# The diagonal mask of the prompt's attention: from products into the scores to selects on the sigmoids

## The chip, the cores and the metric

The kernel runs on one core of one Trainium2 chip. The metric is device time in microseconds (us) of one execution. Three runs of the kernel before the change took 953.34, 955.45 and 955.79 us; their median is 955.45.

## The reference

One layer of a streaming encoder runs for a prompt of 512 rows and for 8 samples of 16 rows, all float32 with 1024 channels. A combined projection `w_in` gives queries, keys and values of 8 heads of 64, the inputs of a short convolution, and two gates. The two branches are merged, go through `w_out`, and are followed by a mixture of 16 experts and an embedding gate.

The change lies in the prompt's attention, which is "stick-breaking" and strictly causal:

```python
z = jnp.einsum('bqhd,bkhd->bhqk', q, k) * (HEAD_DIM ** -0.5)
mask = k_pos[None, :] < q_pos[:, None]
log_keep = jnp.where(mask, jax.nn.log_sigmoid(-z), 0.0)
after = lax.cumsum(log_keep, axis=3, reverse=True) - log_keep
a = jnp.where(mask, jnp.exp(jax.nn.log_sigmoid(z) + after), 0.0)
```

In other words a weight is sigmoid(z) times the product of sigmoid(-z) over all later keys. Where the mask is false, sigmoid(-z) counts as 1 and sigmoid(z) as 0.

## The kernel before

The engines run five programs written out by hand, which meet at semaphores; each engine works through its own list in order. A large product is made of three products of split operands (`three`, L449 to L453): a float32 value is written as a high part (`hh`, `whi`) and a low part (`hl`, `wlo`). ScalarE makes the high part of a weight tile (`split_hi`, L403), VectorE the low part (`split_lo`, L407), and SyncE loads a new weight tile (L383, L390) when the low part of the tile before it in the same slot is done.

The change concerns the stage from about 110 to 245 us. There the attention of the prompt runs in 16 steps, between the products of the convolution's inputs. Step n takes a pair of heads and one block of 128 queries; block i has (i+1)*128 keys, so i runs 0, 1, 2, 3 for each of four pairs. A step passes through these places:

- `scores` (L1804) on TensorE: two products of queries and keys (L1815) into two banks, and then two products of an identity with a constant matrix (`identb`, `diagmask`, L1818) added on the diagonal block. The constant is 0 below the diagonal and -1e30 on and above it.
- `step_sigmoids` (L894) on ScalarE: sigmoid(-z) of both heads into `pkeep`, then sigmoid(z) of both into `pbeta` (all L904), each counted on the semaphore `s_sg`. It waits for the product of the step before.
- `step_weights` (L1316) on VectorE: a scan from the right over each head's `pkeep` (L1322), then the product of `pbeta` with it (recorded as L1159), counted on `s_am`.
- `turned` (L1822) on TensorE: transposes of the weights (L1828), waiting for `s_am`.
- `weights_scalar` (L912) and `weights_vector` (L1333): the two copies `aT` out of the banks. `scores` of step n waits for the copies of step n-2.
- `values` (L1831) on TensorE: the products with the values (L1841). The first of a pair of heads waits for `al` of the pair before.

On TensorE the scores of step n are followed by one half of a convolution product (`conv_half`, 24 products), the turning of step n-1, in some steps a second half, and the values of step n-2. ScalarE and VectorE do the convolution's elementwise work between the parts of the steps (`conv_scalar`, `conv_vector`, `conv` at L1274 and L1276).

GpSimd is no part of a step. Ahead of the stage it stores the keys and values, then issues 16 transfers of 512 KB that fill the DRAM tensor `moe_rows` with zeros (L727 and L728), for the expert stage at 547 us. After them it waits for the convolution's inputs and packs their last rows into `cpk` (L731 to L734).

Of the kernel before, what the change touches and what calls it, by code (L numbers as in the profile page):

```python
# [33 lines left out]
KW = W // P  # L34
# [12 lines left out]
MASKED = -1.0e30  # L47
# [11 lines left out]
F_CC = 3 * NT  # L59
# [51 lines left out]
def program(nc, I, O):  # L111
    ctx = ExitStack()
    with ctx:

        base = 16512
# [11 lines left out]
        def sb(name, shape, dt=F32):  # L127
            t = at(name, shape, dt, cursor[0])
            cursor[0] += size(shape, dt)
            return t  # L130
# [14 lines left out]
                return out if len(out) > 1 else out[0]  # L145

        ident = sb("ident", [P, P])
        identb = sb("identb", [P, P], BF16)
        diagmask = sb("diagmask", [P, P], BF16)
        before = sb("before", [P, P], BF16)  # L150
        onesb = sb("onesb", [P, P], BF16)
        ones1 = sb("ones1", [P, 1])
# [16 lines left out]
        cpk = sb("cpk", [P, KW, 2 + 2 * B])  # L169
# [48 lines left out]
        qT, kT = QK.lay(("qT", [P, KW, T], F32), ("kT", [P, KW, T], F32))  # L218
# [6 lines left out]
        up, us = TAIL.lay(("up", [P, KW, 2 + TP], F32), ("us", [P, KW, B, 2 + TS], F32))  # L225
# [3 lines left out]
        pkeep, pbeta, aT = XR.lay(("pkeep", [P, 2 * TP], F32), ("pbeta", [P, 2, 2 * TP], F32), ("aT", [P, 2, 2, TP], F32))  # L229
# [36 lines left out]
        def sem(name):  # L266
            return ctx.enter_context(nc.semaphore(name))
# [4 lines left out]
        s_made = sem("constants_made")  # L272
# [6 lines left out]
        s_free = sem("banks_read")  # L279
# [16 lines left out]
        s_cpk = sem("last_inputs_packed")  # L296
        s_ncvo = sem("conv_state_stored")
        s_zero = sem("rows_zeroed")
        s_z = sem("scores")
        s_sg = sem("prompt_sigmoids")  # L300
        s_ps = sem("prompt_keep_products")
        s_am = sem("weights_masked")
        s_turn = sem("weights_transposed")
# [119 lines left out]
        STEPS = [(p, i) for p in range(HP) for i in range(KB)]  # L423
        NSTEP = len(STEPS)
        PAIR = bank[3]

        def step_bank(n, r):

            return bank[4 + 2 * (n % 2) + r]

        def keys_of(n):

            return (STEPS[n][1] + 1) * P
# [207 lines left out]
        @block.gpsimd  # L641
        def _(pool):
            pl_ = nc.gpsimd
            for tile, value in ((ident, 0.0), (identb, 0.0), (diagmask, 0.0), (before, 1.0), (onesb, 1.0), (ones1, 1.0),
                                (mhalf, -0.5), (zero, 0.0), (spread, 0.0), (newmask, 0.0), (earlier, 1.0)):
                pl_.memset(tile[:], value).then_inc(s_made, 1)
            pl_.iota(eidx[:], pattern=[[1, NE]], base=0, channel_multiplier=0,
# [4 lines left out]
                     allow_small_or_imprecise_dtypes=True).then_inc(s_made, 1)  # L652
            pl_.iota(nowhere[:], pattern=[[P, 2], [2 * P, NT]], base=NOWHERE, channel_multiplier=1,
                     allow_small_or_imprecise_dtypes=True).then_inc(s_made, 1)
            pool.wait_ge(s_made, 15)
            pl_.affine_select(out=earlier[:], in_=earlier[:], compare_op=ALU.is_gt, fill=0.0, base=0,
                              pattern=[[1, 4], [-1, 4]], channel_multiplier=0).then_inc(s_made, 1)
            pl_.affine_select(out=ident[:], in_=ident[:], compare_op=ALU.not_equal, fill=1.0, base=0,
                              pattern=[[-1, P]], channel_multiplier=1).then_inc(s_made, 1)
            pl_.affine_select(out=identb[:], in_=identb[:], compare_op=ALU.not_equal, fill=1.0, base=0,  # L660
                              pattern=[[-1, P]], channel_multiplier=1).then_inc(s_made, 1)
            pl_.affine_select(out=diagmask[:], in_=diagmask[:], compare_op=ALU.is_gt, fill=MASKED, base=0,
                              pattern=[[-1, P]], channel_multiplier=1).then_inc(s_made, 1)
            pl_.affine_select(out=before[:], in_=before[:], compare_op=ALU.is_gt, fill=0.0, base=0,
                              pattern=[[1, P]], channel_multiplier=-1).then_inc(s_made, 1)
            pl_.affine_select(out=spread[:], in_=spread[:], compare_op=ALU.not_equal, fill=1.0, base=0,
                              pattern=[[0, H], [-1, TS]], channel_multiplier=1).then_inc(s_made, 1)
            pl_.affine_select(out=newmask[:], in_=newmask[:], compare_op=ALU.is_gt, fill=MASKED, base=0,
                              pattern=[[-1, TS]], channel_multiplier=1).then_inc(s_made, 1)
# [58 lines left out]
                pool.dma_start(Xd[bass.ds(e * C, C), :].rearrange("r (a b) -> r a b", b=P),  # L728
                               zero[:, None, :].to_broadcast([P, D // P, P])).then_inc(s_zero, 16)

            pool.wait_ge(s_free, F_CC + 4 * KW)  # L731
            pl_.tensor_copy(cpk[:, :, 0:2], up[:, :, TP:TP + 2]).then_inc(s_cpk, 1)
            for j in range(KW):
                pl_.tensor_copy(cpk[:, j, 2:].rearrange("p (b s) -> p b s", s=2), us[:, j, :, TS:TS + 2]).then_inc(s_cpk, 1)  # L734
            pool.wait_ge(s_trf, G_CONV + 1)
            pool.dma_start(O[4].rearrange("o b j c -> (o b j) c"), ncv[0:2]).then_inc(s_ncvo, 16)
            pool.dma_start(O[7].rearrange("o b j c -> (o b j) c"), ncv[2:]).then_inc(s_ncvo, 16)
# [409 lines left out]
        def _(dve):  # L1147
# [133 lines left out]
            def conv_vector(k):  # L1281

                c, j, h = CONV[k]
                bk = conv_bank(k)
                if c:
                    dve.wait_ge(s_mm, Unit(U_CC + KW * c + j).half(h))
                if c == 1 and h == 0:
                    if j == 0:
                        dve.wait_ge(s_free, F_CC + 2 * KW)
                        dve.wait_ge(s_made, 23)  # L1290
                        dve.wait_ge(s_const, 16 * 9)
                    tt(up[:, j, 2:2 + HALF], bk[:, 0:HALF], ccT[:, j, 0:HALF], ALU.mult).then_inc(s_free, 1)
                elif c == 1:
                    tt(up[:, j, 2 + HALF:2 + TP], bk[:, 0:TP - HALF], ccT[:, j, HALF:TP], ALU.mult)
                    tt(us[:, j, :, 2:2 + TS], bk[:, TP - HALF:HALF].rearrange("p (b s) -> p b s", b=B),
                       ccT[:, j, TP:T].rearrange("p (b s) -> p b s", b=B), ALU.mult).then_inc(s_free, 1)
                elif c == 2:
                    tt(ccT[:, j, half_rows(h)], bk[:, 0:HALF], yc[:, j, half_rows(h)], ALU.mult).then_inc(s_free, 1)
# [17 lines left out]
            def step_weights(n):  # L1316

                nk = keys_of(n)
                for r in range(2):
                    dve.wait_ge(s_sg, 4 * n + 1 + r)  # L1320
                    part_ = pkeep[:, r * nk:(r + 1) * nk][:, ::-1]
                    ve.tensor_tensor_scan(part_, part_, part_, 1.0, ALU.mult, ALU.bypass).then_inc(s_ps, 1)  # L1322
                dve.wait_ge(s_ps, 2 * n + 2)
                dve.wait_ge(s_sg, 4 * n + 4)
                b_ = pbeta[:, n % 2, 0:2 * nk - 1]
                tt(b_, b_, pkeep[:, 1:2 * nk], ALU.mult).then_inc(s_am, 1)

# [83 lines left out]
            for r in range(2):  # L1411
                rows = slice(r * HD, (r + 1) * HD)
# [120 lines left out]
            for k in range(2):  # L1533
                ins = ve.tensor_scalar(ok[:, k], order_[:], float(k), None, ALU.is_equal)
            link(ins)
            for k in range(2):
                ins = tt(Mk[:, k].rearrange("p t (g j) -> p t g j", g=NG), og[:, :, :, None].to_broadcast([P, NT, NG, EG]),
                         ok[:, k, :, None, :].to_broadcast([P, NT, NG, EG]), ALU.mult)
# [95 lines left out]
            with dve.If(over > 0):  # L1634
                ve.memset(gmax[:], 0.0).then_inc(s_o_dve, 3)
                with dve.Fori(0, NE * OV_TILES) as o:
                    dve.wait_ge(s_o_pe, 14 * o + 1)
                    for half in range(2):
                        ins = ve.tensor_copy(oxT[:, 4 * half:4 * half + 4],
                                             bank[4 + half][:, :].rearrange("p (k t) -> p k t", k=4))  # L1640
# [54 lines left out]
        def _(pe):  # L1695
# [73 lines left out]
                for half in range(2):  # L1769
                    tr_rows(G_X + 2 * t + half, hn[:, t % 2, half * W:(half + 1) * W])  # L1770

            pe.wait_ge(s_made, 22)
            x_rows(0)

            def x_between(t, i):
# [28 lines left out]
            def scores(n):  # L1804

                p, i = STEPS[n]
                if n == 0:
                    pe.wait_ge(s_free, F_CC)
                    pe.wait_ge(s_trf, G_CONV)
                if n >= 2:  # L1810
                    pe.wait_ge(s_ta, n - 1)
                    pe.wait_ge(s_tv, n - 1)
                for r in range(2):
                    rows = slice(r * HD, (r + 1) * HD)
                    pe.matmul(step_bank(n, r)[:, 0:keys_of(n)], qT[rows, p, i * P:(i + 1) * P], kT[rows, p, 0:keys_of(n)],  # L1815
                              start=True, stop=False, skip_group_check=True)
                for r in range(2):
                    ins = pe.matmul(step_bank(n, r)[:, i * P:(i + 1) * P], identb[:, :], diagmask[:, :],  # L1818
                                    start=False, stop=True, skip_group_check=True)
                ins.then_inc(s_z, 1)  # L1820

            def turned(n):  # L1822
# [100 lines left out]
            for j in range(KW):  # L1923
                ins = pe.transpose(bank[0][0:2 + 2 * B, j * P:(j + 1) * P], cpk[:, j], ident[:, :])
# [182 lines left out]
            with pe.If(over > 0):  # L2107
                with pe.Fori(0, NE * OV_TILES) as o:
# [57 lines left out]
```

## Time and profile before

| What | us |
|---|---|
| three runs: lowest, median, highest | 953.34, 955.45, 955.79 |
| profiled execution, first to last instruction (the profile gives no other time of it) | 953.1 |
| TensorE busy (matmul) | 879.9 |
| VectorE busy | 590.8 |
| ScalarE busy | 449.5 |
| GpSimd busy | 110.3 |

The profiled execution's span is 2.35 us below the median of the runs. The busy times are sums over the whole span; the engines work beside each other. In the trace PE is TensorE and PEld its weight loads, DVE is VectorE, ACT is ScalarE, POOL is GpSimd, and SPq the instructions that SyncE issues. A letter q behind an engine stands for its queue of issues. A number such as L1818 is a line of the kernel. "x15" behind a row means that fifteen instructions of one kind, without a gap between them, are shown as one. In brackets stands how long the engine had been idle, and what ended that.

### The profile page before, as it was taken

How to read it: one execution, taken by the hardware profiler on the slowest of the kernel's cores; microseconds unless marked ns; L12 is line 12 of the kernel's file. 1: busy time of each engine (PE TensorE's matmuls, PEld its weight loads, DVE VectorE, ACT ScalarE, POOL GpSimd, SP SyncE). 2: the span in 40 equal slices, each digit the busy share in tenths (PEclk: the TensorE clock that was granted, in tenths of full speed). 3: DMA queues.
4: the chain of work that ended last, by engine and by line, in shares of the span. 5: the costliest groups of instructions: out<-in, count | busy, mean ns of one | idle time of the engine just before them, and what ended most of it. 6: DMA issues, size and time to landing. Idle time of an engine off the chain costs nothing.

```text
span 953.1 us, 14708 instructions
## 1 busy us (share of the span) xinstructions
PE 879.9 (92%) x5287; PEld 758.1 (80%) x5287; DVE 590.8 (62%) x757; ACT 449.5 (47%) x652; POOL 110.3 (12%) x169
## 2 busy tenths in 40 slices
PE   5999999899899999999999989999999999982898
PEld 3878888788799998999878877888777777761786
DVE  5476356865434353233434676999888988984752
ACT  5412444333333333222421456888788878873431
POOL 3435620000000000000000040000000000004300
PEclk9999999999999999999999998999999999996799
DMA  8024793120455664533200779999999999996311
GB/s 312 1 89 132 221 293 110 34 78 12 129 163 177 193 183 133 199 97 107 88 23 1 243 288 376 391 394 392 391 394 391 392 392 393 391 389 247 101 45 56
DMA packets 121651, 201.10 MB, mean 211 GB/s; under 512 B 6670, under 2 KB 44206, under 8 KB 121600
## 3 DMA queue, kind: packets, MB, share of 16 engines
q1 hardware_dynamic: 112960, 170.32, 51.3%
q0 software_dynamic: 8640, 30.09, 9.3%
q8 instruction: 34, 0.56, 0.2%
q14 instruction: 17, 0.14, 0.0%
HBM read 173.08 MB, written 27.30 MB: 210 GB/s over the span
## 4 chain that ended last, share of the span: by engine, by line
PE 59%; DMA 12%; SPq 9%; DVE 8%; issue 6%; POOL 3%; ACT 3%; DVEq 0%; POOLq 0%; ACTq 0%
PE bank L451 17%; PE bank L453 16%; PE bank L452 16%; DMA raw<-in_w_exp_down 9%; SPq L383 8%; DVE wlo L407 2%; PE bank L1701 2%; ACT whi L403 2%; PE bank L1868 1%; PE bank L1815 1%; PE bank L1910 1%; DVE qn L1159 1%; DMA moe_rows<-h,slotm 1%; POOL moe_rows L753 1%; PE bank L1884 1%
## 5 line engine op out<-in xcount | busy, mean ns | idle before, releaser
L407 DVE TENSOR_TENSOR wlo<-raw,whi 128x1024 fp32r<-128x1024 f32 (+1 forms) x266 | 313.2, 1194 | 129.1 <-ACT whi L403 119.2
L403 ACT ACTIVATE whi<-raw 128x1024 fp32r<-128x1024 f32 (+1 forms) x266 | 273.4, 1035 | 170.5 <-PE bank L453 120.6
L451 PE MATMUL bank<-hh,whi 128*128 128x320 f32 x448 | 142.8, 319 | 0.0
L452 PE MATMUL bank<-hh,wlo 128*128 128x320 f32 x448 | 138.9, 310 | 0.0
L453 PE MATMUL bank<-hl,whi 128*128 128x320 f32 x448 | 138.8, 310 | 0.0
L451 PE MATMUL bank<-whi,hh 128*128 128x512 f32 x280 | 113.5, 405 | 8.8 <-DVE hl L1159 6.5
L453 PE MATMUL bank<-wlo,hh 128*128 128x512 f32 x280 | 110.7, 395 | 0.0
L451 PE MATMUL bank<-whi,xh 128*128 128x512 f32 x256 | 103.3, 404 | 7.9 <-DVE wlo L407 6.4
L452 PE MATMUL bank<-whi,hl 128*128 128x512 f32 x280 | 110.4, 394 | 0.0
L453 PE MATMUL bank<-wlo,xh 128*128 128x512 f32 x256 | 100.7, 393 | 0.0
L452 PE MATMUL bank<-whi,xl 128*128 128x512 f32 x256 | 100.5, 393 | 0.0
L451 PEld LDWEIGHTS bank<-hh,whi 128*128 128x128 f32 x448 | 84.8, 189 | 0.3 <-issue 0.3
L452 PEld LDWEIGHTS bank<-hh,wlo 128*128 128x128 f32 x448 | 84.8, 189 | 0.0
L453 PEld LDWEIGHTS bank<-hl,whi 128*128 128x128 f32 x448 | 84.4, 188 | 0.0
L451 PEld LDWEIGHTS bank<-whi,hh 128*128 128x128 f32 x280 | 53.5, 191 | 20.5 <-DVE hl L1159 7.7
L451 PEld LDWEIGHTS bank<-whi,xh 128*128 128x128 f32 x256 | 48.5, 190 | 21.8 <-DVE wlo L407 9.5
L453 PEld LDWEIGHTS bank<-wlo,hh 128*128 128x128 f32 x280 | 53.3, 190 | 11.5
L452 PEld LDWEIGHTS bank<-whi,hl 128*128 128x128 f32 x280 | 53.6, 191 | 10.2
L966 ACT ACTIVATE sg<-bank 128x320 f32<-128x320 f32 x32 | 14.0, 437 | 98.2 <-PE bank L453 98.2
L453 PEld LDWEIGHTS bank<-wlo,xh 128*128 128x128 f32 x256 | 48.5, 190 | 10.5
L452 PEld LDWEIGHTS bank<-whi,xl 128*128 128x128 f32 x256 | 48.7, 190 | 9.4
L451 PE MATMUL bank<-whi,mh 128*128 128x512 f32 x128 | 52.1, 407 | 3.0 <-DVE ml L1159 3.0
(251 smaller groups left out, 1295.5 us busy)
## 6 DMA issues: line engine op xcount, KB each, us to landing
raw<-in_w_exp_gate SPq DMA_DIRECT2D x64, 512.0 KB, 12.0
raw<-in_w_exp_up SPq DMA_DIRECT2D x64, 512.0 KB, 11.8
raw<-in_w_exp_down SPq DMA_DIRECT2D x64, 512.0 KB, 12.5
raw<-in_w_in SPq DMA_DIRECT2D x40, 512.0 KB, 6.3
moe_rows<-zero POOLq DMA_DIRECT2D x16, 512.0 KB, 13.1
kc<-in_cache_k SPq DMA_DIRECT2D x16, 512.0 KB, 5.1
vc<-in_cache_v SPq DMA_DIRECT2D x8, 1024.0 KB, 5.2
moe_out<-y POOLq DMA_DIRECT2D x16, 512.0 KB, 6.6
```

The source lines that it names most:

```text
L383: sp.dma_start(raws[u.raw], src).then_inc(s_raw[u.raw], 16)
L403: nc.scalar.activation(part(whi[:, u.slot], short), part(raws[u.raw], short), ACT.Copy).then_inc(s_hi, 1)
L407: nc.vector.tensor_tensor(out=part(wlo[:, u.slot], short), in0=part(raws[u.raw], short), in1=part(whi[:, u.slot], short).bitcast(F32), op= ...
L451: pe.matmul(out, a_hi, b_hi, start=first, stop=False, skip_group_check=True)
L452: pe.matmul(out, a_lo, b_hi, start=False, stop=False, skip_group_check=True)
L453: return pe.matmul(out, a_hi, b_lo, start=False, stop=last, skip_group_check=True)
L753: pool.indirect_dma_start(out=Xd[:, :], out_offset=bass.IndirectOffsetOnAxis(ap=slots[:, k, t:t + 1], axis=0), in_=h2[:, t, :], in_offset= ...
L966: sc.activation(sg[:, half_rows(h)], bank[5 + h][:, 0:HALF], ACT.Sigmoid).then_inc(s_gate, 1)
L1159: return ve.tensor_tensor(out=out, in0=a, in1=b, op=op)
L1701: ins = pe.transpose(out, src, idn)
L1815: pe.matmul(step_bank(n, r)[:, 0:keys_of(n)], qT[rows, p, i * P:(i + 1) * P], kT[rows, p, 0:keys_of(n)], start=True, stop=False, skip_grou ...
L1868: ins = pe.transpose(bank[kb][:, hp * P:(hp + 1) * P], kc[:, 2 * i + kb, hp * P:(hp + 1) * P], ident[:, :])
```

## The change

The constants `identb` and `diagmask` and the products with them go. The scores are left unmasked. Instead GpSimd writes into the diagonal block of the sigmoids, for both heads in one instruction: 1 into `pkeep` and 0 into `pbeta` wherever the key is not before the query. Two new semaphores, `s_km` and `s_bm`, count these masks. The first scan of a step waits for the mask of `pkeep` (which waits for both heads' sigmoids), the product for the mask of `pbeta`. The packing of `cpk` moves behind the masks of step 12.

```diff
@@ constants
-        identb = sb("identb", [P, P], BF16)
-        diagmask = sb("diagmask", [P, P], BF16)
...
+        s_km = sem("prompt_keep_masked")
+        s_bm = sem("prompt_beta_masked")
@@ GpSimd, behind the loop that fills moe_rows
-            pool.wait_ge(s_free, F_CC + 4 * KW)
-            pl_.tensor_copy(cpk[:, :, 0:2], up[:, :, TP:TP + 2]).then_inc(s_cpk, 1)
...
+            def diagonal(tile, n):
+
+                p, i = STEPS[n]
+                return tile.rearrange("p (r k) -> p r k", r=2)[:, :, i * P:(i + 1) * P]
+
+            def step_masked(n):
+
+                nk = keys_of(n)
+                for tile, fill, ready, done in ((pkeep[:, 0:2 * nk], 1.0, 4 * n + 2, s_km),
+                                                (pbeta[:, n % 2, 0:2 * nk], 0.0, 4 * n + 4, s_bm)):
+                    pool.wait_ge(s_sg, ready)
+                    pl_.affine_select(out=diagonal(tile, n), in_=diagonal(tile, n), compare_op=ALU.is_gt, fill=fill, base=0,
+                                      pattern=[[0, 2], [-1, P]], channel_multiplier=1).then_inc(done, 1)
+
+            for n in range(NSTEP):
+                step_masked(n)
+                if n == 12:
+                    pool.wait_ge(s_free, F_CC + 4 * KW)
+                    pl_.tensor_copy(cpk[:, :, 0:2], up[:, :, TP:TP + 2]).then_inc(s_cpk, 1)
...
@@ VectorE, step_weights
+                dve.wait_ge(s_km, n + 1)
                 for r in range(2):
-                    dve.wait_ge(s_sg, 4 * n + 1 + r)
                     part_ = pkeep[:, r * nk:(r + 1) * nk][:, ::-1]
                     ve.tensor_tensor_scan(part_, part_, part_, 1.0, ALU.mult, ALU.bypass).then_inc(s_ps, 1)
                 dve.wait_ge(s_ps, 2 * n + 2)
-                dve.wait_ge(s_sg, 4 * n + 4)
+                dve.wait_ge(s_bm, n + 1)
@@ TensorE, scores
-                              start=True, stop=False, skip_group_check=True)
-                for r in range(2):
-                    ins = pe.matmul(step_bank(n, r)[:, i * P:(i + 1) * P], identb[:, :], diagmask[:, :],
-                                    start=False, stop=True, skip_group_check=True)
+                    ins = pe.matmul(step_bank(n, r)[:, 0:keys_of(n)], qT[rows, p, i * P:(i + 1) * P],
+                                    kT[rows, p, 0:keys_of(n)], start=True, stop=True, skip_group_check=True)
                 ins.then_inc(s_z, 1)
```

On GpSimd, before the change, the list from the stores of the values to the packing of `cpk` reads so (the fill stands in a loop of 16 rounds, so its row is there once):

```order
L726 DMA out<-v 128x512 [waits banks_read] x5
L727 UNCONDITIONAL_BRANCH
L727 ISA
L728 DMA moe_rows<-zero 1024x1x128
L727 REGISTER_ALU
L727 COMPARE_AND_BRANCH
L732 COPY cpk<-up 128x4x2 [waits banks_read]
```

After it, the same place reads so (`prompt_sigmoids` is `s_sg`; the line numbers are those of the changed kernel):

```order
L722 DMA out<-v 128x512 [waits banks_read] x5
L723 UNCONDITIONAL_BRANCH
L723 ISA
L724 DMA moe_rows<-zero 1024x1x128
L723 REGISTER_ALU
L723 COMPARE_AND_BRANCH
L738 AFFINE_SELECT pkeep<-pkeep 128x256 [waits prompt_sigmoids]
L738 AFFINE_SELECT pbeta<-pbeta 128x256 [waits prompt_sigmoids]
L738 AFFINE_SELECT pkeep<-pkeep 128x2x128 [waits prompt_sigmoids]
```

The masks of all steps stand behind the loop of fills, and the packing of `cpk` behind 26 of them.

On VectorE, before the change, the first two steps of the stage read so (the scan is listed as SCALAR_TENSOR_TENSOR):

```order
L407 TENSOR_TENSOR wlo<-raw,whi 128x1024 [waits weights_hi]
L1322 SCALAR_TENSOR_TENSOR pkeep<-pkeep 128x128 [waits prompt_sigmoids] x2
L1159 TENSOR_TENSOR pbeta<-pbeta,pkeep 128x255 [waits prompt_sigmoids,prompt_keep_products]
L1322 SCALAR_TENSOR_TENSOR pkeep<-pkeep 128x256 [waits prompt_sigmoids] x2
L1159 TENSOR_TENSOR pbeta<-pbeta,pkeep 128x511 [waits prompt_sigmoids,prompt_keep_products]
L1333 COPY aT<-bank 128x128 [waits weights_transposed]
```

After it (`prompt_keep_masked` is `s_km`, `prompt_beta_masked` is `s_bm`):

```order
L407 TENSOR_TENSOR wlo<-raw,whi 128x1024 [waits weights_hi]
L1336 SCALAR_TENSOR_TENSOR pkeep<-pkeep 128x128 [waits prompt_keep_masked]
L1336 SCALAR_TENSOR_TENSOR pkeep<-pkeep 128x128
L1173 TENSOR_TENSOR pbeta<-pbeta,pkeep 128x255 [waits prompt_beta_masked,prompt_keep_products]
L1336 SCALAR_TENSOR_TENSOR pkeep<-pkeep 128x256 [waits prompt_keep_masked]
L1336 SCALAR_TENSOR_TENSOR pkeep<-pkeep 128x256
L1173 TENSOR_TENSOR pbeta<-pbeta,pkeep 128x511 [waits prompt_beta_masked,prompt_keep_products]
L1347 COPY aT<-bank 128x128 [waits weights_transposed]
```

No instruction has changed its place on VectorE; what each step waits for has.

## Rows read from the trace of the kernel before

**Rows 1.** The page: its first line, and busy time of each engine.
```profile
span 953.1 us, 14708 instructions
PE 879.9 (92%) x5287; PEld 758.1 (80%) x5287; DVE 590.8 (62%) x757; ACT 449.5 (47%) x652; POOL 110.3 (12%) x169
```
**Rows 2.** GpSimd in order of time: start, length, instruction, idle time before.
```profile
111.21 13.24 POOL L728 DMA_DIRECT2D moe_rows<-zero  x15 [0.21 <-issue]
146.27 0.84 POOL L728 DMA_DIRECT2D moe_rows<-zero  x1 [21.82 <-issue]
198.07 0.19 POOL L732 COPY cpk<-up 128x8 f32<-128x8 f32 x1 [50.96 <-DVE us L1159]
```
**Rows 3.** The fills' tile, from 124 to 130 us (the fifteenth): lengths, starts, landing.
```profile
L728 POOL DMA_DIRECT2D moe_rows<-zero x1: 976/976/976, 123.5 to 123.5; - x1
DMA to landing us min/median/max: 22.2/22.2/22.2
```
**Rows 4.** One stretch: length, POOL on the fills, clock, share of transfer engines, GB/s.
```profile
124.00:142.00 18.00, 0.45 (x1) 1.00 1.02 296
```
**Rows 5.** VectorE in order of time, from 112.5 to 119.5 us.
```profile
112.74 0.74 DVE L1322 TENSOR_TENSOR_SCAN pkeep<-pkeep 128x128 f32<-128x128 f32 x2 [0.36 <-ACT pkeep L904]
113.51 0.42 DVE L1159 TENSOR_TENSOR pbeta<-pbeta,pkeep 128x255 f32<-128x255 f32 x1
115.81 1.27 DVE L1322 TENSOR_TENSOR_SCAN pkeep<-pkeep 128x256 f32<-128x256 f32 x2 [1.87 <-ACT pkeep L904]
117.12 0.69 DVE L1159 TENSOR_TENSOR pbeta<-pbeta,pkeep 128x511 f32<-128x511 f32 x1
119.18 0.29 DVE L1333 COPY aT<-bank 128x128 f32<-128x128 f32 x1 [1.37 <-PE bank L1828]
```
**Rows 6.** TensorE in order of time, from 114 to 121 us.
```profile
115.07 0.29 PE L1818 MATMUL bank<-diagmask,identb 128*128 128x128 bf16 x2
115.17 0.39 PE L451 MATMUL bank<-hh,whi 128*128 128x320 f32 x1
...
118.76 0.38 PE L1828 MATMUL bank<-ident,pbeta 128*128 128x128 f32 x2
120.56 0.92 PE L1815 MATMUL bank<-kT,qT 64*128 64x384 f32 x4 [1.42 <-ACT aT L912]
```
**Rows 7.** SyncE's issues in order of time: first and last of three.
```profile
121.63 0.37 SPq L390 DMA_DIRECT2D raw<-in_w_in  x1
...
141.32 0.37 SPq L390 DMA_DIRECT2D raw<-in_w_in  x1
```
**Rows 8.** GpSimd by line and shape: count, busy us, mean ns, idle before.
```profile
L658 POOL TENSOR_SCALAR_AFFINE_SELECT ident<-ident 128x128 f32<-128x128 f32 x1 | 0.3, 282 | 0.0
...
L668 POOL TENSOR_SCALAR_AFFINE_SELECT newmask<-newmask 128x16 bf16<-128x16 bf16 x1 | 0.2, 189 | 0.0
```
**Rows 9.** The tile cpk: length in ns (least, median, most), first and last start.
```profile
L734 POOL COPY cpk<-us x4: 197/327/1199, 198.2 to 199.6; 128x16 f32<-128x16 f32 x4
```
**Rows 10.** ScalarE in order of time: the first sigmoids of step 1.
```profile
115.40 0.66 ACT L904 ACTIVATE pkeep<-bank 128x256 f32<-128x256 f32 x2 [0.41 <-PE bank L1818]
```
**Rows 11.** Stretches: length, busy PE, PEld, DVE, ACT, POOL, clock, transfer share, GB/s.
```profile
887.00:893.00 6.00, 5.71 (x17) 4.75 (x18) 5.06 (x6) 1.63 (x3) 1.80 (x3) 0.50 0.58 180
...
572.50:579.40 6.90, 5.43 (x16) 4.39 (x17) 1.38 (x2) 1.66 (x3) 0.00 (x0) 0.51 1.01 351
```
**Rows 12.** TensorE by line and shape, from 110 to 246 us: the diagonal products.
```profile
L1818 PE MATMUL bank<-diagmask,identb 128*128 128x128 bf16 x32 | 4.7, 230 | 0.0
```
**Rows 13.** TensorE's waits, from 110 to 246 us: total us, times, longest.
```profile
PE bank L1841 <- DVE al L1159: 2.2, 1, 2.2
PE bank L1815 <- DVE aT L1333: 1.1, 1, 1.1
```
**Rows 14.** The chain that ended last, at step 14's scans: start, length.
```profile
215.72 1.82 DVE pkeep L1322 x2
```
**Rows 15.** SyncE's waits over the whole span: total us, times, longest.
```profile
SPq L575 <- DVE h L1164: 52.2, 1, 52.2
```

More of the change, by code:

```diff
@@ L643, in _ @@
             pl_ = nc.gpsimd
-            for tile, value in ((ident, 0.0), (identb, 0.0), (diagmask, 0.0), (before, 1.0), (onesb, 1.0), (ones1, 1.0),
+            for tile, value in ((ident, 0.0), (before, 1.0), (onesb, 1.0), (ones1, 1.0),
                                 (mhalf, -0.5), (zero, 0.0), (spread, 0.0), (newmask, 0.0), (earlier, 1.0)):
@@ L654, in _ @@
                      allow_small_or_imprecise_dtypes=True).then_inc(s_made, 1)
-            pool.wait_ge(s_made, 15)
+            pool.wait_ge(s_made, 13)
             pl_.affine_select(out=earlier[:], in_=earlier[:], compare_op=ALU.is_gt, fill=0.0, base=0,
@@ L658, in _ @@
             pl_.affine_select(out=ident[:], in_=ident[:], compare_op=ALU.not_equal, fill=1.0, base=0,
[L659 to L662, printed above, removed]
                               pattern=[[-1, P]], channel_multiplier=1).then_inc(s_made, 1)
@@ L729, in _ @@
                                zero[:, None, :].to_broadcast([P, D // P, P])).then_inc(s_zero, 16)
-            pool.wait_ge(s_free, F_CC + 4 * KW)
-            pl_.tensor_copy(cpk[:, :, 0:2], up[:, :, TP:TP + 2]).then_inc(s_cpk, 1)
-            for j in range(KW):
-                pl_.tensor_copy(cpk[:, j, 2:].rearrange("p (b s) -> p b s", s=2), us[:, j, :, TS:TS + 2]).then_inc(s_cpk, 1)
+            def diagonal(tile, n):
[13 more added lines that the diff above has]
+                    pl_.tensor_copy(cpk[:, :, 0:2], up[:, :, TP:TP + 2]).then_inc(s_cpk, 1)
+                    for j in range(KW):
+                        pl_.tensor_copy(cpk[:, j, 2:].rearrange("p (b s) -> p b s", s=2), us[:, j, :, TS:TS + 2]
+                                        ).then_inc(s_cpk, 1)
             pool.wait_ge(s_trf, G_CONV + 1)
@@ L1289, in conv_vector @@
                         dve.wait_ge(s_free, F_CC + 2 * KW)
-                        dve.wait_ge(s_made, 23)
+                        dve.wait_ge(s_made, 19)
                         dve.wait_ge(s_const, 16 * 9)
@@ L1770, in x_rows @@
                     tr_rows(G_X + 2 * t + half, hn[:, t % 2, half * W:(half + 1) * W])
-            pe.wait_ge(s_made, 22)
+            pe.wait_ge(s_made, 18)
             x_rows(0)
@@ L1814, in scores @@
                     rows = slice(r * HD, (r + 1) * HD)
-                    pe.matmul(step_bank(n, r)[:, 0:keys_of(n)], qT[rows, p, i * P:(i + 1) * P], kT[rows, p, 0:keys_of(n)],
-                              start=True, stop=False, skip_group_check=True)
-                for r in range(2):
-                    ins = pe.matmul(step_bank(n, r)[:, i * P:(i + 1) * P], identb[:, :], diagmask[:, :],
-                                    start=False, stop=True, skip_group_check=True)
+                    ins = pe.matmul(step_bank(n, r)[:, 0:keys_of(n)], qT[rows, p, i * P:(i + 1) * P],
+                                    kT[rows, p, 0:keys_of(n)], start=True, stop=True, skip_group_check=True)
                 ins.then_inc(s_z, 1)
```

## The prediction

> **What bounds the kernel now.** I read the page's span and busy line first. The reader is to see that TensorE is busy for nearly all of the span, so an idle stretch of it in the middle is likely to cost its full length [rows 1]. Then I read GpSimd's own order of time around the attention stage, because the change gives that engine work in a chain where it had none [rows 2]. From 111.21 us it issues the sixteen transfers that fill moe_rows with zeros. Fifteen go out in 13.24 us; the sixteenth starts only at 146.27, after 21.82 us in which the engine is held. Nothing else stands on GpSimd until the copies at 198.07, so before the change the hold costs nothing.
>
> What ends it: the fifteenth fill started at 123.5 and landed 22.2 us later, at 145.7 [rows 3]; the sixteenth starts half a microsecond after. In that time the transfer engines are full, at 296 GB/s [rows 4]. So the hold is paced by the transfers.
>
> The attention steps run in this stretch. Step 0's sigmoids, scans and product are over by 113.9 [rows 5], long before TensorE wants them at 118.76, where it turns step 0's weights without a wait; it waits only at 120.56, for ScalarE's copy aT [rows 6].
>
> **The front, which decides.** In the changed program the masks of step 0 stand on GpSimd behind all sixteen fills. VectorE's first scan waits for the mask of pkeep, the product for the mask of pbeta, TensorE's turning of step 0 for that product. So TensorE stops at 118.7, after two conv halves, until GpSimd is free and the chain has run.
>
> Queued behind the waiting scan on VectorE are step 1's scans, the copy aT of step 0 and every low-part split; behind the missing product on ScalarE the sigmoids of step 1. SyncE's loads wait for the splits. The three issued from 121.63 to 141.32 will therefore not run beside the fills [rows 7]; they are 512 KB each, the first two 1.05 MB. At 296 GB/s they are worth 3.5 us, with all three 5.3. I take 3.7: the sixteenth fill starts at 142.6, and after its own 0.84 us GpSimd is free at 143.4. The bounds are 141.8 (5.3 us saved) and 147.1 (nothing saved).
>
> A mask over two blocks of 128x128 is not in the trace. The nearest row is a select over 128x128 f32 at 0.28 us [rows 8]; the price lies between that and its double, 0.56, and I take 0.4, below the middle, since an eighth of the elements (128x16) still costs 0.19.
>
> The two engines also hold each other up: four equal copies on GpSimd took 0.197 us at the least and 1.199 at the most [rows 9], the longest beside a split of VectorE. So I let the mask of pbeta and a scan run one after the other; if they ran together, 0.4 us would go from each of the two steps below.
>
> The Trainium skill, "SBUF — State Buffer", section "Who interferes with whom", says that a VectorE instruction with two SBUF inputs and a GpSimd instruction that reads SBUF exclude each other for a whole instruction. The copies agree with it; by that rule the front is as I sum it, without it 0.8 us shorter.
>
> From 143.4: two masks 0.8, two scans 0.74, product 0.42 [rows 5], hand-overs 0.1: TensorE turns step 0 at 145.5, not 118.76. Then step 1, which before ran under the conv half: sigmoids 0.66 [rows 10], mask 0.4, scans 1.27, the other mask between them 0.4, product 0.69, and VectorE's copy aT of step 0, 0.29, behind them. With hand-overs that is 3.9 us, so the scores of step 2 start at 149.4 instead of 120.56: **28.8 us late**. Bounds: 25.9 (free at 141.8, masks at 0.28, nothing held up) and 33.2 (free at 147.1, masks at 0.56).
>
> **The clock.** After an idle stretch the granted clock is half for a while. From 887 to 893 TensorE is busy for 5.71 us at 0.50, after 18 us of idleness; from 572.5 to 579.4 for 5.43 us at 0.51 [rows 11]. The same work at the upper level takes half, so such a return costs 2.7 to 2.9 us. Here the idleness is 27 us with a short piece of work at 145.5. I take 2.7 and, since two rows are few, half of it less and more as bounds, 1.4 and 4.1 (an estimate).
>
> **The steps after that.** Thirty-two diagonal products go. Their busy time is 4.7 us [rows 12], but they overlap with what stands beside them: between the start of a pair and the start of the conv product behind it lie 0.10 us (115.07 and 115.17 [rows 6]). Sixteen pairs give 1.6 us; the bound is 4.7.
>
> Each step gains a detour of the second sigmoid, a mask and the second mask, about 1.2 us. What hides it: in most steps VectorE waits for TensorE's conv half between the product and the copy aT, and ScalarE's copy comes still later. Without that cover it costs its 1.2 us. It is gone in step 14, where the chain that ended last runs through the scans at 215.72 [rows 14]: 1.2. Steps 8 and 10 are bound by VectorE's conv work, which the masks hold up: TensorE waits there 1.1 us for aT and 2.2 for al [rows 13]. I take 0.6 each, between 0 and the two masks' 0.8. Together 2.4, between 0 and 5 (steps 9, 12 and 13 losing theirs too). Against the 1.6 saved that is +0.8, from -4.7 to +3.4.
>
> The two memsets and two selects less at the start are hidden by the first loads. The cpk copies go behind step 12's masks, still some 35 us before their use. Behind the attention stage I find nothing that gives time back: SyncE waits 52.2 us for the normed rows h before the first expert weights [rows 15], so the expert stage starts as much later as the stage before ends.
>
> **The sum**: 28.8 + 2.7 + 0.8 = 32.3 us on a profiled span of 953.1, so a span of 985.4. The median of the three runs is 955.45, 2.35 over that span; with that the time is 987.7, and with the lowest run, 953.34, it is 985.6. I forecast 987.
>
> **Rivals.**
> - *Every step pays.* If the cover in the steps is thinner than I read it, the fifteen steps behind the first pay 1.2 us each, 18 instead of 2.4: 1003. For it speaks that the idle times of VectorE before its copies aT are only 1 to 2 us; against it that in the whole stage TensorE waits on VectorE only in steps 8 and 10 [rows 13]. 8%.
> - *The hold is not there.* The reason of the 21.82 us is named by no row ("issue"). If the sixteenth fill goes straight behind the fifteenth, GpSimd is free at 125.3 and the same chain starts step 2's scores at 131.3: 10.7 late, with the clock and the steps 14.2, so 970. Against it: the sixteenth starts right after the fifteenth's landing. 6%.
> - *Not slower.* If the fills' spans on GpSimd are only the time of its queue and a mask can run among them, step 0's product is ready before TensorE reaches it. That decides when the mask of pkeep starts before 116.6 (118.76 less 2.1). Then only the products' saving is left, 1.6 to 4.7, and the masks hide: about 952. Against it: the engine runs its instructions in order, and in the whole of 111 to 124 it shows fills back to back [rows 2]. 4%.
> - That the change doesn't do what it says I leave no share: in the changed order the products are gone and the masks stand before the scans.
>
> **How the numbers follow.** 82% for the forecast, 8, 6 and 4 for the rivals. About 0.3%, 2.9 us, is what a measurement of this kernel can tell from no change. The third rival lies around that edge, so 0.02 faster and 0.02 within; all else is slower, 0.96. The forecast's bounds are 25.9 + 1.4 - 4.7 = 22.6 and 33.2 + 4.1 + 3.4 = 40.7 over 955.45: 978 to 996. I give 977 to 996 and leave both slower rivals out.
>
> **What would show it.** In the changed profile GpSimd's first mask should start at 142 to 147, just behind the sixteenth fill. TensorE should show one idle stretch of about 27 us ending with the turning of step 0, and a second of about 3.5 us before the scores of step 2, with the clock at half around them. SyncE's three loads should come behind it. Step 14's scans should start about 0.9 us later after their sigmoids. From 250 us on everything should be as before, 32 us later. I am wrong if the first mask starts before 130, if TensorE idles in most steps, or if the later stages are shorter than before.

## The result, and the profile after the change

The changed kernel took 989.63 us, the median of five runs (988.12 to 990.87). The kernel before took 955.79 beside it (five runs, 953.34 to 956.52). The ratio is 1.0362, with a 95% interval from 1.0349 to 1.0376. It is slower, by 34 us; forecast were 987, in a range from 977 to 996.

The profiled run took 988.82 us. These are the first line of its page, the busy times of the engines (which answer to [rows 1]) and the granted clock in 40 slices.

```profile
span 987.1 us, 14686 instructions
PE 883.0 (89%) x5255; PEld 759.3 (77%) x5255; DVE 593.5 (60%) x757; ACT 449.9 (46%) x652; POOL 129.9 (13%) x197
...
PEclk9999958999999999999999998999999999996799
```

The span is 34.0 us longer, while TensorE is busy for 3 us more than before. So it has not more to do; it stands idle. The clock line falls in its sixth and seventh slice, around 123 to 173 us, where that of the kernel before shows 9.

GpSimd in order of time shows where the wait comes from. It answers to [rows 2]; the columns are start, length, instruction, and in brackets the idle time before it and what ended that.

```profile
111.98 13.22 POOL L724 DMA_DIRECT2D moe_rows<-zero  x15 [0.20 <-issue]
145.99 0.85 POOL L724 DMA_DIRECT2D moe_rows<-zero  x1 [20.78 <-issue]
146.77 0.50 POOL L738 TENSOR_SCALAR_AFFINE_SELECT pkeep<-pkeep 128x256 f32<-128x256 f32 x1
147.13 0.49 POOL L738 TENSOR_SCALAR_AFFINE_SELECT pbeta<-pbeta 128x256 f32<-128x256 f32 x1
149.58 0.41 POOL L738 TENSOR_SCALAR_AFFINE_SELECT pkeep<-pkeep 128x256 f32<-128x256 f32 x1 [1.95 <-ACT pkeep L918]
150.06 0.86 POOL L738 TENSOR_SCALAR_AFFINE_SELECT pbeta<-pbeta 128x256 f32<-128x256 f32 x1
```

The hold before the sixteenth fill is still there, 20.78 us instead of 21.82. The fifteenth fill's row and its landing, as [rows 3]:

```profile
L724 POOL DMA_DIRECT2D moe_rows<-zero x1: 978/978/978, 124.2 to 124.2; - x1
...
DMA to landing us min/median/max: 21.2/21.2/21.2
```

It lands at 145.4, and again the sixteenth starts half a microsecond later. The two masks of step 0 follow right behind that fill. The last row of GpSimd's is a mask that ran beside two scans of VectorE: 0.86 us, where the same shape in the row above took 0.41.

VectorE in order of time answers to [rows 5].

```profile
147.30 0.93 DVE L1336 TENSOR_TENSOR_SCAN pkeep<-pkeep 128x128 f32<-128x128 f32 x2 [34.15 <-POOL pkeep L738]
148.26 0.42 DVE L1173 TENSOR_TENSOR pbeta<-pbeta,pkeep 128x255 f32<-128x255 f32 x1
150.02 1.44 DVE L1336 TENSOR_TENSOR_SCAN pkeep<-pkeep 128x256 f32<-128x256 f32 x2 [1.34 <-POOL pkeep L738]
151.49 0.69 DVE L1173 TENSOR_TENSOR pbeta<-pbeta,pkeep 128x511 f32<-128x511 f32 x1
152.10 0.28 DVE L1347 COPY aT<-bank 128x128 f32<-128x128 f32 x1
```

It stood idle for 34.15 us, until the mask. The copy aT of step 0 comes last, behind all of step 1. TensorE then (answering to [rows 6]) turns step 0 at 148.74 and starts the scores of step 2 at 152.53:

```profile
148.74 0.69 PE L1839 MATMUL bank<-ident,pbeta 128*128 128x128 f32 x2 [29.20 <-DVE pbeta L1173]
152.53 1.65 PE L1829 MATMUL bank<-kT,qT 64*128 64x384 f32 x4 [3.10 <-DVE aT L1347]
```

TensorE's waits from 110 to 285 us answer to [rows 13]; the columns are the total, the number of times and the longest. One wait of 29.2 us outweighs everything else.

```profile
PE bank L1839 <- DVE pbeta L1173: 29.2, 1, 29.2
PE bank L1829 <- DVE aT L1347: 4.8, 4, 3.1
PE bank L1852 <- DVE al L1173: 3.5, 2, 2.5
```

The chain of waits names the same thing from the other side. These are its pieces from 124.5 to 147.7 us: start, length, what ran or "issue", where the engine waited for nothing that the profile shows.

```profile
124.54 21.43 issue
...
146.15 0.62 issue
146.77 0.51 POOL pkeep L738
147.30 0.38 DVE pkeep L1336
```

SyncE's loads of [rows 7] are gone from the stretch, as forecast. Between these two issues there is none:

```profile
113.18 0.37 SPq L390 DMA_DIRECT2D raw<-in_w_in  x1
...
153.54 0.37 SPq L390 DMA_DIRECT2D raw<-in_w_in  x1
```

But the fills did not go faster for it. The same stretch as [rows 4], in the same columns:

```profile
124.00:142.00 18.00, 1.21 (x2) 0.50 0.99 267
```

The transfers from 127 to 142 us by queue (packets, MB, share of 16 engines' time) in the changed kernel:

```profile
q0 software_dynamic: 1110, 4.01, 99.2%
```

and in the kernel before:

```profile
q0 software_dynamic: 1080, 3.94, 89.9%
q1 hardware_dynamic: 1117, 0.56, 12.5%
```

Queue q0 carries the fills, q1 SyncE's loads. Without the loads' 0.56 MB the fills moved 4.01 MB instead of 3.94. The engines are as full as before, with less to show for it: 267 GB/s instead of 296.

Where the 34.0 us arose, by the start of the first score product of a step on TensorE, and of the copy of ncv behind the stage, against the kernel before:

| Place | before, us | later after, us |
|---|---|---|
| scores of step 0 | 110.22 | 0.77 |
| scores of step 2 | 120.56 | 31.96 |
| scores of step 3 | 129.53 | 33.36 |
| scores of step 8 | 169.86 | 33.27 |
| scores of step 14 | 214.03 | 33.34 |
| scores of step 15 | 220.61 | 34.22 |
| ncv copy | 243.41 | 35.67 |
| end | 953.1 | 34.0 |

Three places make the loss: the front (31.2), step 2 to 3 (1.40), and step 14 to the end of the stage (2.3). In the eleven steps between nothing accumulates, and behind the stage 1.7 come back. The 0.77 ahead of the stage stands where TensorE does the same work in both kernels, and is there before the first mask: some 0.6 of it stand at 22 us already, behind products from 17.6 to 18.9 us that took 0.63 us each instead of 0.40, and 0.2 are left of a stretch at the lower clock at 49.9 (below). That it comes from the change is not shown: in e1, which has the same masks, this place is 0.17 early.

Stretches at the lower clock answer to [rows 11]: length, busy PE, PEld, DVE, ACT, POOL, clock, transfer share, GB/s. The changed kernel first.

```profile
49.90:53.40 3.50, 3.50 (x12) 2.81 (x11) 3.50 (x4) 1.54 (x2) 0.00 (x0) 0.51 0.70 190
121.60:155.80 34.20, 3.96 (x12) 2.52 (x13) 4.94 (x9) 4.23 (x11) 6.79 (x11) 0.50 0.71 197
152.50:155.80 3.30, 3.27 (x10) 2.23 (x11) 1.15 (x2) 1.58 (x4) 0.41 (x1) 0.51 0.28 78
224.00:227.40 3.40, 3.15 (x8) 1.68 (x9) 0.10 (x1) 1.04 (x3) 0.00 (x0) 0.50 0.00 0
254.70:258.20 3.50, 3.36 (x9) 1.86 (x10) 0.71 (x1) 1.32 (x4) 0.01 (x1) 0.51 0.26 75
```

In the kernel before, the first of these stretches ran at the full clock, and so did the place of the last (219.5 to 223.0 us, at 1.00). Two others did not:

```profile
49.90:53.40 3.50, 3.50 (x19) 2.82 (x18) 3.50 (x5) 0.94 (x1) 0.00 (x0) 1.00 0.78 226
190.20:193.70 3.50, 3.42 (x13) 1.54 (x14) 0.52 (x2) 0.39 (x1) 0.00 (x0) 0.51 0.00 0
381.40:384.80 3.40, 3.40 (x15) 3.40 (x14) 1.26 (x2) 0.00 (x0) 0.00 (x0) 0.50 0.86 324
```

At 0.50 to 0.51 TensorE runs at 1.2 GHz, at 1.00 at 2.4. The stretch from 121.6 to 155.8 is the idleness and its return. The others are about 3.5 us each. The one at 190.2 before and the one at 224.0 after are the same place of the program and cancel out; so do two more, at 248.3 before and 285.5 after, both at 0.50. The three that only one kernel has are worth 1.6 us (49.9, of which 1.4 are back by 75 us), 1.45 (254.7) and 1.5 (381.4).

### The profile page after: what moved, and what is told of

Read it like the earlier page. It is cut to its first block, busy times and chain, and to the rows that moved or that the text cites. A ratio compares the mean times of both kernels' runs of the same rounds, so it can differ in the third digit from the quotient of the medians.

```text
span 987.1 us, 14686 instructions
## 1 busy us (share of the span) xinstructions
PE 883.0 (89%) x5255; PEld 759.3 (77%) x5255; DVE 593.5 (60%) x757; ACT 449.9 (46%) x652; POOL 129.9 (13%) x197
## 4 chain that ended last, share of the span: by engine, by line
PE 58%; DMA 13%; SPq 9%; issue 8%; DVE 7%; ACT 2%; POOL 2%; POOLq 0%; DVEq 0%; ACTq 0%
PE bank L451 17%; PE bank L453 16%; PE bank L452 16%; DMA raw<-in_w_exp_down 10%; SPq L383 8%; PE bank L1715 2%; DVE wlo L407 2%; PE bank L1879 1%; ACT whi L403 1%; PE bank L1829 1%; PE bank L1921 1%; POOL moe_rows L767 1%; DMA x<-in_x_prompt 1%; PE bank L1991 1%; DMA moe_rows<-h,slotm 1%
## 5 line engine op out<-in xcount | busy, mean ns | idle before, releaser
L1336 DVE TENSOR_TENSOR_SCAN pkeep<-pkeep 128x128 f32<-128x128 f32 (+3 forms) x32 | 26.7, 874 | 55.0 <-POOL pkeep L738 54.9
```

## The experiments

The theory: the loss is the place of step 0's masks behind sixteen fills whose last one is held. Rivals: each step pays for its detour through GpSimd; the clock after the wait makes much of the loss; the hold is set by the bytes under way, so that it can't be avoided. The first four kernels ran on one chip beside the kernel before (953.07 us there, median of 17 runs), the last three on another beside it (954.74, 29 runs); where their traces are read against e1's, that one is of the first chip.

### e1_between: one fill behind each step's masks

The loop of fills goes; GpSimd issues one fill after the masks of each step. Everything else of the change stays.

```diff
-            with pool.Fori(0, NE) as e:
-                pool.dma_start(Xd[bass.ds(e * C, C), :]...
...
             for n in range(NSTEP):
                 step_masked(n)
+                pool.dma_start(Xd[n * C:(n + 1) * C, :].rearrange("r (a b) -> r a b", b=P),
+                               zero[:, None, :].to_broadcast([P, D // P, P])).then_inc(s_zero, 16)
```

> The changed kernel, but each of the sixteen fills of moe_rows is issued by GpSimd behind the masks of one attention step instead of all sixteen ahead of step 0. Theory (the loss is the masks' place behind the fills): step 0's mask starts at about 114, TensorE no longer stops before the turning of step 0, the scores of step 2 start within 1 us of 121.5, the clock stays up, and about 33 of the 34 us are gone: 954 to 959, the rest being step 14's 0.9 us and its fall of the clock. Rival (every step pays for the detour over GpSimd, or the masks and VectorE hold each other up): the shift of the scores against before grows by about 1 us in every step, 965 to 975.

Measured: 955.35 us (12 runs), ratio 1.002 (1.0006 to 1.0034). GpSimd in order of time:

```profile
112.86 0.41 POOL L735 TENSOR_SCALAR_AFFINE_SELECT pkeep<-pkeep 128x256 f32<-128x256 f32 x1 [2.03 <-ACT pbeta L917]
113.23 0.41 POOL L735 TENSOR_SCALAR_AFFINE_SELECT pbeta<-pbeta 128x256 f32<-128x256 f32 x1
113.58 0.88 POOL L740 DMA_DIRECT2D moe_rows<-zero  x1
115.75 0.40 POOL L735 TENSOR_SCALAR_AFFINE_SELECT pkeep<-pkeep 128x256 f32<-128x256 f32 x1 [1.29 <-ACT pkeep L917]
```

The masks of step 0 run at 112.86 instead of 146.77, and the loss is gone but for 0.2%. All the masks, all the detours and all sixteen fills are still in this kernel; only the order on GpSimd differs. Against the kernel before, the scores of step 2 start 0.33 us earlier, those of step 8 0.48 and those of step 11 0.37 earlier. So "every step pays" has fallen.

### e2_fifteen: the sixteenth fill behind the last masks

Fifteen fills stay ahead of the masks, and the one that is held goes behind them.

```diff
-            with pool.Fori(0, NE) as e:
+            with pool.Fori(0, NE - 1) as e:
...
+            pool.dma_start(Xd[(NE - 1) * C:((NE - 1) + 1) * C, :].rearrange("r (a b) -> r a b", b=P),
+                           zero[:, None, :].to_broadcast([P, D // P, P])).then_inc(s_zero, 16)
             pool.wait_ge(s_trf, G_CONV + 1)
```

> The changed kernel with fifteen fills ahead of step 0 and the sixteenth behind the last step's masks. Theory (the sixteenth issue alone is held, until the fifteenth has landed): GpSimd is free at about 125.5, step 0 is turned at about 127.6, the scores of step 2 start at about 131.4, 11 us later than before the change: 966 to 971. Rival (the engine is held by the fills' transfers as such, whatever the count): GpSimd is free near 145 again, 986 to 991. Second rival (what is not held goes on without a cost): 955 to 958.

Measured: 967.6 us (4 runs), ratio 1.0152 (1.013 to 1.0175). GpSimd:

```profile
111.99 13.22 POOL L724 DMA_DIRECT2D moe_rows<-zero  x15 [0.21 <-issue]
125.02 0.63 POOL L738 TENSOR_SCALAR_AFFINE_SELECT pkeep<-pkeep 128x256 f32<-128x256 f32 x1
```

Straight behind the fifteenth fill the engine is free, and the first mask runs at 125.02. The scores of step 2 are 10.34 us late, instead of 31.96. So the one held issue is worth 21.6 us, and the time of the other fifteen most of what is left. The second rival of the forecast, a program without the hold, was priced at 970.

### e3_wide_zeros: the same bytes in pieces of 4 KB

Each fill has 512 KB in pieces of 512 bytes, 1024 of them, as the code cuts it. Here it reads a cleared tile as wide as a row, so that a piece is 4 KB and a fill has 128. All sixteen stay ahead of the masks. GpSimd also waits for the fills before the tile's place is used again; that wait, behind the last step, is left out below.

```diff
+            pool.wait_ge(s_hn, NT)
+            link(pl_.memset(lnb[:, :], 0.0))
...
-                pool.dma_start(Xd[bass.ds(e * C, C), :].rearrange("r (a b) -> r a b", b=P),
-                               zero[:, None, :].to_broadcast([P, D // P, P])).then_inc(s_zero, 16)
+                pool.dma_start(Xd[bass.ds(e * C, C), :], lnb[:, :]).then_inc(s_zero, 16)
```

> The changed kernel with all sixteen fills ahead of step 0, but read from a tile with 4 KB of zeros in each partition (the norm weights' tile, cleared by GpSimd) instead of 512 B read eight times: the same bytes to the same rows, an eighth of the pieces. Theory (the hold is a limit on how many pieces stand in the queue, not on bytes): the sixteenth issue isn't held, GpSimd is free before 127 and the time is 960 to 971. Rival (the hold lasts for the bytes): the sixteenth still starts after 138, 983 to 991.

Measured: 969.03 us (4 runs), ratio 1.0167 (1.0144 to 1.0189). GpSimd at the last fill, and the transfers from 127 to 134 us:

```profile
124.53 0.53 POOL L726 DMA_DIRECT2D moe_rows<-lnb  x1 [0.29 <-issue]
125.06 0.43 POOL L739 TENSOR_SCALAR_AFFINE_SELECT pkeep<-pkeep 128x256 f32<-128x256 f32 x1
```

```profile
DMA packets 791, 2.87 MB, mean 410 GB/s; under 512 B 91, under 2 KB 91, under 8 KB 791
```

The fills' queue from 112.1 to 124.5 us, from the first fill to the sixteenth:

```profile
q0 software_dynamic: 1050, 3.82, 83.7%
```

The sixteenth fill starts at 124.53 without a hold. At that moment the fills had not landed: of the 7.86 MB of the fifteen issued, 3.82 had moved at most, so at least 4.0 MB were under way. In the changed kernel the sixteenth was held until the fifteenth had landed, that is until none of the fills' bytes were under way. So bytes under way don't hold an issue by themselves, nor do sixteen issues. What differs is the pieces, in number and in length, and the tile that they are read from, once here and eight times over there; they changed together, and which of them makes the hold stays open. One thing about bytes isn't excluded: when the hold began in the changed kernel, the fills' queue had moved 3.17 MB at most since the first fill, so at least 4.7 MB were under way, against at least 4.0 here. The time is nearly that of e2, got in another way: the masks wait only for the issues.

### e4_warm: TensorE kept busy through the wait

125 products whose result nobody reads stand before the turning of step 0, and 11 behind it. The wait stays.

```diff
+            def warm(n):
+                for _ in range(n):
+                    pe.matmul(PAIR[:, :], hh[:, 0, 0:P], hh[:, 0, 0:W], start=True, stop=True, skip_group_check=True)
...
+                if n == 1:
+                    warm(125)
                 if n:
                     turned(n - 1)
+                if n == 1:
+                    warm(11)
```

> The changed kernel, with 125 products of 512 columns whose results nobody reads in TensorE's list ahead of the turning of step 0, and 11 behind it, to fill the time in which it waits there. Theory (of the 34 us some 1.5 are the clock's, lost after the idle time): the granted clock stays at 1.00 through the wait, the scores of step 2 start as late as in the changed kernel (32 us), those of step 3 0.9 to 1.6 us less late than its 33.4: 987 to 989. Rival (the clock costs nothing there, the 1.4 us between steps 2 and 3 are the masks'): the scores of step 3 are 33.4 us late again, 989 to 991.

Measured: 986.06 us (4 runs), ratio 1.0347 (1.0319 to 1.0375). That is 1 us below what was expected, and the ratio can't be told from the changed kernel's, 1.0362; the trace has to decide. TensorE's wait for the turning, GpSimd's first mask, and the stretch behind the wait, to be read against the changed kernel's stretch from 152.5:

```profile
PE bank L1839 <- DVE pbeta L1173: 0.6, 1, 0.6
```

```profile
146.44 0.50 POOL L738 TENSOR_SCALAR_AFFINE_SELECT pkeep<-pkeep 128x256 f32<-128x256 f32 x1
```

```profile
152.50:155.80 3.30, 3.30 (x23) 2.75 (x21) 1.88 (x3) 1.64 (x4) 1.31 (x2) 1.00 0.40 115
```

The idleness is filled, the clock stays at 1.00, and in these 3.3 us 23 products run instead of 10. The scores of step 2 are still 31.64 us late; those of step 3 are 31.56 late instead of 33.36. So between the two steps the return of the clock cost 1.4 to 1.5 us (+1.40 after, -0.08 here). The 0.3 us before them are not the clock's: the first mask starts at 146.44 here and at 146.77 in the changed kernel, and from it to the scores of step 2 both take 5.76 us. The clock's share is about a twentieth of the loss. The clock is a consequence of the wait, not its price.

### e5_products_kept: masks and products both

From e1, with the constants and the 32 products of before put back in.

```diff
-                    ins = pe.matmul(step_bank(n, r)[:, 0:keys_of(n)], ... start=True, stop=True, skip_group_check=True)
+                    pe.matmul(step_bank(n, r)[:, 0:keys_of(n)], ... start=True, stop=False, skip_group_check=True)
+                for r in range(2):
+                    ins = pe.matmul(step_bank(n, r)[:, i * P:(i + 1) * P], identb[:, :], diagmask[:, :],
+                                    start=False, stop=True, skip_group_check=True)
```

> The kernel with the fills between the steps, but with the products of the constant into the scores kept, so that the mask is written twice. It prices the products alone. Theory (they cost TensorE the 0.08 to 0.10 us between their start and the next product, per step): the steps' starts of scores lose 0.08 us in each step against the kernel with the fills between, 1.2 us by step 14, 955.5 to 958. Rival (they cost their busy time or more, 0.15 to 0.3 us per step): 2.4 to 4.7 us by step 14, 958 to 961. Second rival (nothing, it lies under other work): no difference in any step.

Measured: 955.89 us (10 runs), ratio 1.0016 (0.9998 to 1.0035) against the kernel before. The time alone tells nothing from e1. The trace does: against e1 the scores of step 0 are 0.33 us late (from ahead of the stage), of step 3 0.56, of step 7 0.85, of step 11 1.12. That is 0.07 us a step, 0.79 over eleven; for sixteen steps about 1.2 us (an estimate; from step 12 on falls of the clock lie between the two traces). The 4.7 us of [rows 12] were mostly hidden.

### e6_masks_twice: each mask written two times

From e1, with a second, equal mask ahead of each, which changes nothing in the values.

```diff
+                    link(pl_.affine_select(out=diagonal(tile, n), in_=diagonal(tile, n), compare_op=ALU.is_gt, fill=fill, base=0,
+                                      pattern=[[0, 2], [-1, P]], channel_multiplier=1))
```

> The kernel with the fills between the steps, with every mask written twice, the second after the first is done. That makes each step's detour over GpSimd about 1 us longer (two more selects of 0.4 us and their hand-overs) and tells how thick the cover is. Theory (waits for the convolution's halves and ScalarE's copies hide the detour in all steps but 14, with 0.3 to 2 us left): the start of the scores falls behind the kernel with the fills between by 0.5 to 1.5 us at step 14 and by less than 1 us in all the other steps together: 956 to 960. Rival (the cover was just used up): every step falls behind by 0.5 to 1 us, 963 to 971.

Measured: 957.76 us (10 runs), ratio 1.0036 (1.002 to 1.0051). Against e1 the start of the scores is 1.00 us late at step 0 (again from ahead of the stage), 1.01 at step 3 and 1.01 at step 7: for eight steps a doubled detour costs nothing, so the cover holds there. Then it is 1.32 at step 8, 1.41 at step 9 and 1.85 at step 11. From step 14 to 15 it grows by 0.71. These are the places where the masks stand on the path: 8, 10 and 14, as the forecast named them, each with less than a microsecond.

### e7_heads_apart: pkeep masked one head at a time

From e1, so that the first head's scan needn't wait for both heads' sigmoids.

```diff
+                for r in range(2):
+                    block = pkeep[:, r * nk + i * P:r * nk + (i + 1) * P]
+                    pool.wait_ge(s_sg, 4 * n + 1 + r)
+                    pl_.affine_select(out=block, in_=block, compare_op=ALU.is_gt, fill=1.0, base=0,
+                                      pattern=[[-1, P]], channel_multiplier=1).then_inc(s_km, 1)
...
-                dve.wait_ge(s_km, n + 1)
                 for r in range(2):
+                    dve.wait_ge(s_km, 2 * n + 1 + r)
```

> The kernel with the fills between the steps, with the mask of pkeep written for each head by itself, so that the first scan waits for the first head's sigmoid and mask alone. Theory (step 14's loss of 0.9 us is the detour before the first scan: second sigmoid 0.44, mask 0.41, hand-overs): the first scan starts 0.5 to 0.6 us sooner after its sigmoid, step 14 loses 0.3 to 0.5 us instead of 0.9, and the time falls by 0.4 us, or by 2 us if the fall of the clock behind step 14 goes too: 953 to 955. Rival (the loss in step 14 comes from the mask of pbeta between the scans): no change, 954.5 to 956.

Measured: 955.08 us (12 runs), ratio 1.0008 (0.9996 to 1.0021). Step 14 in e1, the sigmoids of pkeep, their mask and the scans, and then the same three in this kernel:

```profile
213.12 0.87 ACT L917 ACTIVATE pkeep<-bank 128x384 f32<-128x384 f32 x2 [1.60 <-PE bank L1828]
...
214.14 0.40 POOL L735 TENSOR_SCALAR_AFFINE_SELECT pkeep<-pkeep 128x256 f32<-128x256 f32 x1 [3.87 <-ACT pkeep L917]
...
214.58 1.97 DVE L1335 TENSOR_TENSOR_SCAN pkeep<-pkeep 128x384 f32<-128x384 f32 x2 [2.88 <-POOL pkeep L735]
```

```profile
216.46 0.87 ACT L923 ACTIVATE pkeep<-bank 128x384 f32<-128x384 f32 x2 [1.60 <-PE bank L1834]
...
217.10 1.36 POOL L736 TENSOR_SCALAR_AFFINE_SELECT pkeep<-pkeep 128x128 f32<-128x128 f32 x2 [3.80 <-ACT pkeep L923]
...
217.42 2.22 DVE L1341 TENSOR_TENSOR_SCAN pkeep<-pkeep 128x384 f32<-128x384 f32 x2 [2.37 <-POOL pkeep L736]
```

The first scan starts 0.96 us after the first sigmoid instead of 1.46. But the second mask now runs beside the first scan, and both take longer: two masks 1.36 us, the scans 2.22 instead of 1.97. Step 14 to 15 then grows by 0.64 us against the kernel before, instead of 0.89 in e1. Half a microsecond was won and half of that given back. Expected were 0.3 to 0.5 at step 14 and at most 955 in all, so both were missed by little; 955.08 lies in the rival's range too, and it is the first scan's earlier start that speaks for the theory. No version with masks on GpSimd was faster than the kernel before; this one can't be told from it.

## Why the prediction was right

The main step held: the masks stood behind the sixteenth fill, TensorE stopped once for that chain, and the steps behind it lost little. The sum of 32.3 us for the span came within 1.7 of the measured 34.0, and part of that is luck: the front was taken 2.4 too small and the clock 1.3 too large. By its terms:

| Term | forecast, us | measured, us | from |
|---|---|---|---|
| front, to the scores of step 2 | 28.8 | 31.2 | 31.96 - 0.77 |
| clock behind the wait | 2.7 | 1.4 | steps 2 to 3 |
| steps 3 to 15 | 0.8 | 0.9 | 34.22 - 33.36 |
| elsewhere | 0 | 0.5 | 0.77, then 1.45 at the stage's end, then -1.7 |

- **The hold, the term that was mis-sized.** I took 3.7 us off it because SyncE's loads would leave room to the fills. They left the stretch, but the fills took 34.0 us from the first to the sixteenth instead of 35.1: 1.0 us was won. GpSimd was free at 146.84, not at 143.4; 0.77 of that is the late start of the stage, so 2.7 us are the error. What I held to be a shared rate was the fills' own: alone they ran the transfer engines 99.2% of the time at 267 GB/s, and in pieces of 4 KB, from the wider tile, at 410 (e3). The bound, "nothing saved", held the value. The Trainium skill, "DMA: Bandwidth & Descriptors", section "Specifications", gives 512 bytes as the least transfer for line rate; the fills here, with pieces of that length, stayed well below the 410 that the same bytes reached in e3, and the measurement decides.
- **The chain behind it** went as summed: 5.7 us from GpSimd free to the scores of step 2, forecast 6.0. Masks beside nothing took 0.40 to 0.41 us, as taken. That a mask and VectorE's scans hold each other up was right too: 0.86 us for the mask and 1.44 for the scans together, where they take 0.41 and, in [rows 5], 1.27 alone. But the mask cost the scans 0.17 us, where I took its whole 0.4; one after the other the three would have made 1.68. That the two hold each other up agrees with the rule of the Trainium skill's "SBUF — State Buffer", section "Who interferes with whom", that the forecast weighed; that they exclude each other for whole instructions these numbers don't show.
- **The clock behind the wait** was about half of the forecast. The two rows I took it from were stretches in which TensorE was busy for 5.4 and 5.7 us at half the clock; here it came back after 3.3 us of the steps' work.
- **The steps.** Products about -1.2 us where I took -1.6 (e5). The detour is hidden in steps 0 to 7 and bare at 8, 10 and 14 (e6). Step 14 cost 0.9 where I took 1.2, the others together about what the products gave, so that the shift is 33.36 at step 3 and 33.34 at step 14.
- **Behind the stage** I forecast nothing given back. The shift goes from 35.67 at 279 us to 34.0 at the end; the half-clock stretch that only the kernel before has at 381.4 is worth 1.5 of it (35.9 ahead of it, 34.4 behind). Some 0.5 more go around 540 us; what makes them was not followed.
- **The rivals.** "Every step pays" (1003) fell by e1 and e6. "The hold is not there" (970) did not come true for the changed kernel, but it was met when the hold was taken away: 967.6 and 969.03. "Not slower" asked for a mask before 116.6; it came at 146.77.

## What to carry to other kernels

An engine that looks idle may be held: before work is put on it, read what stands in its queue ahead, transfers that it issues included, and when the last of them is let go. A hold on an engine off the path costs nothing until something that others wait for is queued behind it; the cure here was the order on that engine (e1: some 32 of the 34 us back for moving the fills), or fewer and larger pieces (e3: about 18 back). And don't count on a transfer to take up the bandwidth that a neighbour gives up: these fills gained 1.0 us of 35.

## What the hardware showed that was not expected

- GpSimd's issue was held with fills of 1024 pieces and not with fills of 128 pieces and the same bytes; one issue took 0.53 us instead of 0.85 to 1.24.
- Packets don't tell the pieces: their mean is 3.6 KB in both cases (4.01 MB in 1110, 2.87 MB in 791), and yet the rate is 267 or 410 GB/s.
- Falls of the clock to 1.2 GHz come and go between nearly equal programs, at 1.3 to 1.6 us each in the cases of this document. Here is the stretch of the kernel before from 190.2 us, at 0.51 there, in e1:

```profile
190.20:193.70 3.50, 3.21 (x19) 2.48 (x19) 0.51 (x2) 2.04 (x4) 0.40 (x1) 1.00 0.00 0
```

e1 gained 1.35 us against the kernel before at this place (from 0.37 early at step 11 to 1.72 early at step 12) without any change in its work. A difference of this size between two profiled executions is no evidence for a change.
